# The loop over further expert blocks moved into the middle of the second expert stage

### What is the reference?

```python
def _hier_moe(h, wg, bg, we, be, w_gate, w_up, w_down):
    ...
    g_sel = jnp.argmax(g_logits, axis=-1)
    ...
    top_v, top_i = lax.top_k(e_sel_logits, MOE_TOP_K)
    weights = g_w[:, None] * jax.nn.softmax(top_v, axis=-1)
    expert = g_sel[:, None] * MOE_EXPERTS_PER_GROUP + top_i
    ...
    def expert_block(args):
        xblk, eid = args
        return (jax.nn.silu(xblk @ w_gate[eid]) * (xblk @ w_up[eid])) @ w_down[eid]
    ...
    y_s = yb[dest] * w_s[:, None].astype(h.dtype)
    return jnp.zeros((T, D), h.dtype).at[tok_s].add(y_s)
```

### What was edited?

On each engine the call of `overflow` moves from the end of the stage to a place behind the 17th expert (`MID = 16`): on TensorE behind its down product, on ScalarE behind its store, on VectorE behind the 18th activation, on GpSimd ahead of the gather of pair 10, on SyncE behind the load of the 17th expert's down piece. The body loads its weights into the three ring slots that come next in the ring (`spare`) and no longer into slots 0 to 2, and its waits name the 17th expert's results where they named the last one's. SyncE's wait for all 96 pieces and TensorE's wait for the last result at the end fall away.

```diff
@@ -2239,6 +2239,10 @@
                 order += [(e + 1, 0), (e + 1, 1)] if e + 1 < E else []
                 order.append((e, 2))
             number = {what: n for n, what in enumerate(order)}
+            MID = E // 2
+            assert MID % 4 == 0
+            spent = number[MID, 2]
+            spare = [(spent + 1 + q) % RING_H for q in range(3)]
 
             def load_piece(sp, n):
                 e, kind = order[n]
@@ -2279,28 +2283,25 @@
             with nc.Block() as block:
                 @block.sync
                 def _(sp):
-                    for n in range(RING_H, 3 * E):
-                        load_piece(sp, n)
-                    sp.wait_ge(piece_used, 3 * E)
-
                     def body(i):
+                        sp.wait_ge(piece_used, spent - 4)
                         e = sp.value_load(over_expert[0:1, bass.ds(i, 1)], min_val=0, max_val=E - 1)
                         for q, w in enumerate((w_gate, w_up, w_down)):
-                            sp.dma_start(wb[:, q, :], w[bass.ds(e, 1)].rearrange("a (p c) n -> p (a c n)", p=P)).then_inc(
+                            sp.dma_start(wb[:, spare[q], :], w[bass.ds(e, 1)].rearrange("a (p c) n -> p (a c n)", p=P)).then_inc(
                                 over_landed, 16)
                         sp.wait_ge(over_y, i + 1)
                         sp.sem_inc(k.sp_passed.sem, 1)
+                    for n in range(RING_H, spent + 1):
+                        load_piece(sp, n)
                     overflow(sp, r, body)
+                    for n in range(spent + 1, 3 * E):
+                        load_piece(sp, n)
 
                 @block.gpsimd
                 def _(pool):
                     gather_pair(pool, 0)
                     gather_pair(pool, 1)
                     list_tokens(k, r, pool)
-                    for q in range(2, PAIRS):
-                        pool.wait_ge(x_turned, q - 1)
-                        gather_pair(pool, q)
-                    pool.wait_ge(x_turned, PAIRS)
                     def body(i):
                         pool.tensor_copy(over_index[:, :], over_token[:, bass.ds(i, 1)])
                         pool.drain()
@@ -2308,7 +2309,11 @@
                             out=xg[0:B, 0, :], out_offset=None, in_=rows_d,
                             in_offset=bass.IndirectOffsetOnAxis(ap=over_index[:, 0:1], axis=0)).then_inc(over_gathered, 16)
                         pool.wait_ge(over_turned, i + 1)
-                    overflow(pool, r, body)
+                    for q in range(2, PAIRS):
+                        pool.wait_ge(x_turned, q - 1)
+                        if q == MID // 2 + 2:
+                            overflow(pool, r, body)
+                        gather_pair(pool, q)
 
                 @block.tensor
                 def _(pe):
@@ -2370,16 +2375,9 @@
                             pe.wait_ge(y_taken, e)
                         matmuls_down(actT[:, e % 2, :, :], slot).then_inc(piece_used, 1)
 
-                    turn_pair(0)
-                    turn_pair(1)
-                    hidden(0)
-                    for e in range(E):
-                        if e + 1 < E:
-                            hidden(e + 1)
-                        down(e)
-                    pe.wait_ge(y_taken, E)
-
                     def body(i):
+                        pe.wait_ge(y_taken, MID + 1)
+                        pe.wait_ge(xt_ready, MID // 2 + 2)
                         pe.wait_ge(over_gathered, i * 16 + 16)
                         pe.sem_inc(k.passed.sem, 1)
                         for c in range(KC):
@@ -2389,16 +2387,24 @@
                         pe.wait_ge(over_xt, i + 1)
                         pe.wait_ge(over_landed, i * 48 + 48)
                         xs = xt[:, 0, :, 0:B]
-                        matmuls_up(0, xs, 0)
-                        matmuls_up(2, xs, 1).then_inc(over_hidden, 1)
+                        matmuls_up(0, xs, spare[0])
+                        matmuls_up(2, xs, spare[1]).then_inc(over_hidden, 1)
                         pe.wait_ge(over_act, i + 1)
                         pe.sem_inc(k.passed.sem, 1)
                         matmuls_turn(act_[:, 0, :]).then_inc(over_act_turned, 1)
                         pe.wait_ge(over_actT, i + 1)
-                        matmuls_down(actT[:, 0, :, :], 2).then_inc(over_down, 1)
+                        matmuls_down(actT[:, 0, :, :], spare[2]).then_inc(over_down, 1)
                         pe.wait_ge(over_y, i + 1)
                         pe.sem_inc(k.passed.sem, 1)
-                    overflow(pe, r, body)
+                    turn_pair(0)
+                    turn_pair(1)
+                    hidden(0)
+                    for e in range(E):
+                        if e + 1 < E:
+                            hidden(e + 1)
+                        down(e)
+                        if e == MID:
+                            overflow(pe, r, body)
 
                 @block.scalar
                 def _(act):
@@ -2418,6 +2424,18 @@
                             act.wait_ge(act_ready, e - 1)
                         tanh(th[:, e % 2, :], e % 2).then_inc(tanh_ready, 1)
 
+                    def body(i):
+                        act.wait_ge(over_hidden, i + 1)
+                        tanh(th[:, 0, :], 0).then_inc(over_tanh, 1)
+                        act.wait_ge(over_act_turned, i + 1)
+                        turned(actT[:, 0, :, :]).then_inc(over_actT, 1)
+                        act.wait_ge(y_stored[0], 32 * (MID // 2 + 1))
+                        act.wait_ge(over_stored, i * 32 + Signal.HEAD)
+                        act.wait_ge(over_down, i + 1)
+                        act.activation(yb[:, 0, :], k.ps[:, 7, :], ACT.Copy)
+                        act.drain().then_inc(over_y, 1)
+                        store(bass.ds(i * B + E * B, B), yb[:, 0, :], over_stored)
+                    act.sem_inc(over_stored, Signal.HEAD)
                     hidden(0)
                     for e in range(E):
                         if e + 1 < E:
@@ -2430,22 +2448,11 @@
                         act.activation(yb[:, e % 2, :], k.ps[:, 7, :], ACT.Copy)
                         act.drain().then_inc(y_taken, 1)
                         store(slice(e * B, (e + 1) * B), yb[:, e % 2, :], y_stored[e % 2])
+                        if e == MID:
+                            overflow(act, r, body, lambda: act.sem_inc(over_stored, 32))
+                            act.wait_ge(over_stored, Signal.HEAD + 32 * OVER)
                     for n in range(2):
                         act.wait_ge(y_stored[n], 16 * E)
-
-                    def body(i):
-                        act.wait_ge(over_hidden, i + 1)
-                        tanh(th[:, 0, :], 0).then_inc(over_tanh, 1)
-                        act.wait_ge(over_act_turned, i + 1)
-                        turned(actT[:, 0, :, :]).then_inc(over_actT, 1)
-                        act.wait_ge(over_stored, i * 32 + Signal.HEAD)
-                        act.wait_ge(over_down, i + 1)
-                        act.activation(yb[:, 0, :], k.ps[:, 7, :], ACT.Copy)
-                        act.drain().then_inc(over_y, 1)
-                        store(bass.ds(i * B + E * B, B), yb[:, 0, :], over_stored)
-                    act.sem_inc(over_stored, Signal.HEAD)
-                    overflow(act, r, body, lambda: act.sem_inc(over_stored, 32))
-                    act.wait_ge(over_stored, Signal.HEAD + 32 * OVER)
 
                 @block.vector
                 def _(dve):
@@ -2464,6 +2471,13 @@
                         dve.tensor_copy(xt[:, q % 2, :, :].rearrange("p (a c) n -> p a (c n)", a=2),
                                         k.ps[:, 4:6, :]).then_inc(xt_ready, 1)
 
+                    def body(i):
+                        dve.wait_ge(over_turned, i + 1)
+                        dve.tensor_copy(xt[:, 0, :, 0:B], k.ps[:, 4:6, :].rearrange("p a (c n) -> p (a c) n", n=P)[:, :, 0:B])\
+                            .then_inc(over_xt, 1)
+                        dve.wait_ge(over_tanh, i + 1)
+                        activations(0, 0)
+                        product(0, 2).then_inc(over_act, 1)
                     take_pair(0)
                     take_pair(1)
                     for e in range(E):
@@ -2475,15 +2489,8 @@
                         product(e % 2, 2 + e % 2).then_inc(act_ready, 1)
                         if e >= 1 and (e - 1) % 2 and (e - 1) // 2 + 2 < PAIRS:
                             take_pair((e - 1) // 2 + 2)
-
-                    def body(i):
-                        dve.wait_ge(over_turned, i + 1)
-                        dve.tensor_copy(xt[:, 0, :, 0:B], k.ps[:, 4:6, :].rearrange("p a (c n) -> p (a c) n", n=P)[:, :, 0:B])\
-                            .then_inc(over_xt, 1)
-                        dve.wait_ge(over_tanh, i + 1)
-                        activations(0, 0)
-                        product(0, 2).then_inc(over_act, 1)
-                    overflow(dve, r, body)
```

(2 more changed lines are left out.)

### What did one profiled run look like?

How to read it: one execution, slowest core, us unless ns; L and a number is a source line. 1 busy time by engine, 2 the same in 40 slices (tenths; PEclk the granted TensorE clock), 3 DMA queues, 4 the chain that set the end, 5 groups by cost and what they waited for, 6 DMA issues and landing times. The chain is left out here.

```text
span 3766.3 us, 61862 instructions
## 1 busy us (share of the span) xinstructions
PE 3134.6 (83%) x27303; PEld 2145.5 (57%) x27303; DVE 1132.6 (30%) x1902; ACT 543.8 (14%) x995; POOL 198.6 (5%) x170
## 2 busy tenths in 40 slices
PE   3998489989888999985999999875977587887784
PEld 1454378888533444443999999862436254544442
DVE  0302477777542111345111111014013562111012
ACT  0001233333211000011000100101011141000000
POOL 0000012111100000000100000000000000100000
PEclk8999689999978999987999999887985698999997
DMA  8322312211304324614677777622100104899994
GB/s 350 120 70 77 92 50 55 68 51 27 141 13 119 102 75 152 250 38 152 202 273 276 238 268 279 239 87 97 67 1 0 62 0 201 350 426 427 427 427 154
DMA packets 246708, 612.13 MB, mean 163 GB/s; under 512 B 27188, under 2 KB 136278, under 8 KB 230968
## 3 DMA queue, kind: packets, MB, share of 16 engines
q1 hardware_dynamic: 217704, 522.93, 37.7%
q10 hardware_dynamic: 15968, 54.41, 3.8%
q0 software_dynamic: 12784, 30.99, 3.0%
HBM read 565.64 MB, written 42.63 MB: 162 GB/s over the span
## 5 line engine op out<-in xcount | busy, mean ns | idle before, releaser
L2648 PE MATMUL ps<-moe_xt,moe_wb 128*128 128x152 f32 (+1 forms) x3520 | 457.4, 292 | 2.3 <-DVE moe_xt L2810 2.3
L2648 PEld LDWEIGHTS ps<-moe_xt,moe_wb 128*128 128x128 f32 x3520 | 452.7, 194 | 2.9 <-issue 2.1
L1614 PE MATMUL ps<-ffn_h,ffn_wb 128*128 128x512 f32 x704 | 304.3, 595 | 15.5 <-PEq L1509 15.5
L2328 PE MATMUL ps<-hier_wb,hier_xt 128*64 128x256 f32 x2048 | 244.1, 394 | 73.4 <-DMA hier_wb<-in_expert_w_up 44.6
L2328 PEld LDWEIGHTS ps<-hier_wb,hier_xt 128*64 128x64 f32 x2048 | 160.5, 142 | 168.6 <-issue 62.0
L1614 PEld LDWEIGHTS ps<-ffn_h,ffn_wb 128*128 128x128 f32 x704 | 134.5, 191 | 185.4 <-issue 185.4
L2655 PE MATMUL ps<-moe_hT,moe_wb 128*128 128x152 f32 (+1 forms) x1760 | 227.2, 290 | 0.0
L2655 PEld LDWEIGHTS ps<-moe_hT,moe_wb 128*128 128x128 f32 x1760 | 222.7, 190 | 0.0
L834 PE MATMUL ps<-AT,X 64*64 64x64 f32 x4608 | 167.3, 229 | 35.3 <-DVE X L1120 18.9
L834 PEld LDWEIGHTS ps<-AT,X 64*64 64x64 f32 x4608 | 156.8, 143 | 47.0 <-issue 25.6
L1683 PE MATMUL ps<-ffn_g,ffn_wd 128*128 128x512 f32 x352 | 153.0, 598 | 2.6 <-PEq L1577 2.6
(11 more groups left out here) (487 smaller groups left out, 4061.8 us busy)
## 6 DMA issues: line engine op xcount, KB each, us to landing
moe_wb<-in_moe_w SPq DMA_DIRECT2D x60, 2048.0 KB, 10.4
hier_wb<-in_expert_w_gate SPq DMA_DIRECT2D x32, 2048.0 KB, 37.7
hier_wb<-in_expert_w_up SPq DMA_DIRECT2D x32, 2048.0 KB, 37.9
hier_wb<-in_expert_w_down SPq DMA_DIRECT2D x32, 2048.0 KB, 38.5
moe_wb<-in_moe_w SPq DMA_DIRECT2D x30, 1536.0 KB, 8.3
wb_ada<-in_ada_w SPq DMA_DIRECT2D x8, 3072.0 KB, 18.6
ada_late<-in_ada_w ACTq DMA_DIRECT2D x8, 3072.0 KB, 9.6
ffn_wb<-in_ffn_w SPq DMA_DIRECT2D x22, 1024.0 KB, 7.8
```

The costliest lines, as they stand in the source:

```text
L1614: mm = pe.matmul(k.ps[:, bank + q, :], wb[:, j, q, c, o * P:(o + 1) * P], h[:, c, :], start=c == 0, stop=c == KC - 1)
L2328: mm = pe.matmul(k.ps[both_halves(a), bank, 0:256], xs[:, c, :], wb[:, slot, at:at + 256], start=c == 0, stop=c == KC - 1)
L2648: mm = pe.matmul(k.ps[:, bank, 0:width], wb[:, slot, at:at + P], xs[:, c, :], start=c == 0, stop=c == KC - 1)
```

### What were the times without the change?

| | |
|---|---|
| median of three runs | 3768.14 us (3761.12 to 3775.26) |
| profiled execution, its own time | 3768.12 us |
| span of its profile | 3766.3 us |
| granted TensorE clock, mean | 0.902 of full speed |
| busy: TensorE / VectorE / ScalarE / GpSimd | 83% / 30% / 14% / 5% |
| HBM read, written | 565.64 MB, 42.63 MB |
| gate and up products (L2328), whole stage | 2048 matmul instructions, 3212.3 to 3686.2 us |

### What was predicted before the run?

The prediction took the kernel, where the loop goes, to be bound by the weight stream at 426 to 427 GB/s. With 0 in the middle and minus 8 us at the end, 3768 became 3760 us, 8 in 10 between 3746 and 3773.

### Did it help?

The kernel needs nearly the same time, 0.46% less.

The changed kernel took 3749.49 us in the median of the first comparison (3747.15 to 3760.43, 6 runs) against 3769.33 us before (6 runs): ratio 0.9954, 95% interval 0.994 to 0.9967. Both are gains, of 19.8 and of 7.2 us; why they differ is part of what follows.

A forecast was written before the change was run, and what follows sets the result against it.

The forecast's parts named there:

- 8 us of passes: End of the stage: about 8 us of the 10.7 us were empty passes, which the change takes off the path.
- the landing of the last stores: End of the stage: last stores issued at 3701.85 land 3.1 us after their issue, near 3705; ScalarE's passes follow.
- 2 to 3 for the end of the block: End of the stage: of 10.7 us before the first gather, an estimated 2 to 3 belong to the block's end.
- the sum: Whole kernel: 0 in the middle, minus 8 us at the end, 3768 to 3760 us, about 0.2%.
- blamed ScalarE: End of the stage: ScalarE makes its 15 empty passes only after its last stores have landed.
- 8 us of pause: Middle of the stage: the same passes stop each engine for some 8 us, at no cost to the whole.
- a full weight stream: Middle of the stage: the weight stream stays full through the pause, and the last weights arrive when they did.
- TensorE catching up: After the middle pause: TensorE finds two pieces landed and catches up with roughly 3 us slack per expert over 15 experts.
- two pieces fell behind: Middle of the stage: the stream loses only two of about seven outstanding pieces.
- the feared fall: After the middle pause: TensorE's clock falls, costing 53 us less some 26 of slack, ending near 3787 us; slower had 0.06.
- six experts: After the middle pause, if the clock falls: six experts at half clock each need 24 instead of 14.7 us.
- the half per cent that had most of the chance: Whole kernel: a change within 0.5% had chance 0.87, against 0.07 for faster and 0.06 for slower.

### Why was the prediction right in the main and wrong in the sizes?

**The main cause.** The 15 passes of the loop are empty with this input, but they cost time wherever nothing covers them. At the end of the stage nothing did: the first gather of the combination waited 13.9 us behind the issue of the last stores, and 4.1 us with the loop in the middle. That 9.8 us is what the change is worth; of the 19.8 us that the first comparison measured the rest lies outside this stretch. Leaving the loop out altogether gave 9.4 us (3756.0 against 3765.4), so the middle is as good as nowhere; 15 more passes at the end cost 10.7 us, and putting TensorE's passes alone back there cost 9.6 us.

**The end: the passes as forecast, the stores' landing missed.** The prediction took 8 us of passes off the end: of 10.7 us between the landing of the last stores, which it put near 3705, and the gather it kept 2 to 3 for the end of the block. ScalarE's load of the number and its 15 passes took 8.3 us (3706.32 to 3714.63), as forecast. But measured were 9.8 us off the end. The other 1.5 us is a later release, which the sum did not have: ScalarE went on 4.5 us after the issue of its last stores before the change, and 2.9 us after it. It was waiting for the stores themselves, which land in shares: 31 of the 32 semaphore marks that they set were in by 3704.78, and the last came at 3706.30. Of the 2.4 us that the 8.3 leave of the 10.7 only some 1.1 us are the end of the block: in the changed kernel ScalarE was released at 3694.80 and the gather began at 3695.95. Ahead of the late mark a 16 KB packet of instructions was under way in the kernel before (3703.67 to 3705.12). With the loop twice at the end there was such a packet again, and the last mark came 1.2 us behind the others; in the other six profiles there was none, and ScalarE went on 2.9 us after the issue. That fits a packet which holds up one share of the stores; no run took the packet alone away, and what asked for it is not shown.

**The end: a path that the prediction did not see.** The prediction blamed ScalarE, which starts its passes after its stores have landed. TensorE starts when its last result is taken, but its passes take 0.76 us against 0.51, and before the change it drained at 3713.74, 1.05 us ahead of ScalarE. By these two times, moving ScalarE's loop alone could have won about 1 us; that is an estimate, no run did it. With 15 passes at the end on TensorE alone the gather came 12.8 us behind the stores' issue, with ScalarE drained 8.7 us ahead of TensorE; with the passes on all engines there, and the stores landed in time, it was 12.7 us. So TensorE's passes alone account for 8.7 of the 9.8 us. That ScalarE came last before the change follows from its late release: 1.5 us earlier it would have drained ahead of TensorE. The Trainium skill's "Advanced Engine Details and Errata", section "Control Flow Timing", has about 108 ns for a compare-and-branch; in this trace such a record lasts 45 to 55 ns on ScalarE and 214 to 229 on TensorE in most passes, and the measured ones decide.

**The middle: free, though the pause was longer than forecast.** The prediction had 8 us of pause, a full weight stream, and TensorE catching up. TensorE's own loop took 12.3 us (3457.97 to 3470.23); matmuls that it had started before covered the first 3.6 of them, and 8.9 us were idle. Between two issues of weight pieces 15.2 us passed (3461.58 to 3476.80) where it was some 5 before, so two pieces fell behind, as forecast; the weights kept coming at 425 GB/s, and in the 25 us behind it TensorE was busy for 24.5, on pieces that had landed meanwhile. With the passes doubled the idle time was 20.9 us, the stream still 426 GB/s, and the stage no more than 1.2 us longer. Each piece lands 38 us after its issue, so a pause of 12 or 24 us doesn't empty the ring.

**The clock: the feared fall came and cost nothing that lasted.** The way to slower was a fall of the clock behind the pause, to cost 53 us. The granted clock was 0.81 of full speed in the 25 us with the pause, a mix of the two levels of 2.4 and 1.2 GHz, and 64 matmuls behind it took 9.77 us where others took 7.08; in the next 25 us it was 0.98. Part of one expert was slow, not six experts. (The 53 us go by 23.5 us for a slow expert; with the 24 that the prediction states they would be 56.)

**The whole: in the range, in part by luck.** 3760 us was forecast and 3749.5 measured, within 3746 to 3773, and 0.46% lies within the half per cent that had most of the chance. But a gain of 19.8 us is more than double the 8 forecast, and the end of the stage shows only 9.8 of it. Some 8 us of the difference between the two profiles lay ahead of the stage, in code that is the same: the router began at 3161.7 instead of 3170.0 us. Of these 8.3 us 7.6 arose within 200 us of the recurrent scan in the first block, where the granted clock was 1.00 in the changed kernel's profile and 0.94 and 0.98 in that of the kernel before. That does not come with the change: a second profile of the same changed kernel had 0.94 and 0.98 there too, lost 7.4 us in the same code, and began the router at 3178.8 us. Eight profiles, with the loop at the end or not, start it between 3161.2 and 3178.8 us.

A second comparison of the changed kernel, 12 runs against 23, gave 7.2 us in the medians (ratio 0.9976, interval 0.9964 to 0.9987, which is 5 to 13.5 us; the first interval, 0.994 to 0.9967, is 12 to 23 us). The 9.8 us of the end lie within the second interval and below the first. They are shown by profiles and by the runs that add or remove passes there; the rest of the first 19.8 us is put down to the scatter of executions. The profiles speak for that; no run isolates it, and a shift of a few microseconds with the build is not excluded. What makes the clock fall in one execution and not in another stays open.

### What carries over to other kernels?

A loop that does nothing still takes its passes on every engine: 15 of them took 8.3 us on ScalarE and 12.2 on TensorE here, and at a stage boundary whatever of them outlasts the other waits is paid: 8.7 us for TensorE's alone. Put such a loop where the kernel waits for a deep queue of loads; the cover is the time that the loads under way last (a piece landed 38 us after its issue here, and 21 us of idle time cost 1.2 us at most), and the stretch behind it has to show idle time on the paused engine to catch up. When a change is worth less than the scatter of a long kernel (24 us in 35 runs here), read its worth from the stretch where it acts, from one marked instruction to another, in more than one profile.

### What did the hardware show that was not expected?

- An empty pass is slower on TensorE (0.76 us in the mean) than on ScalarE (0.51 us), with compare-and-branch records of some 220 against some 50 ns: from one to the next record it is 0.28 against 0.16 us, twice in a pass.
- Two executions of the same program were 17.1 us apart at the same instruction 3.2 ms into the run, and 7.4 us of that arose in 200 us of the same code, with a granted clock of 1.00 against 0.94 and 0.98.
- In both of the profiles where a 16 KB packet of instructions was loaded while the last 256 KB of stores were under way, one of their 32 landing marks came 1.5 and 1.2 us behind the other 31; in the six profiles without such a packet none did. No run took the packet alone away.
